# Copies within DRAM in elements of 4 to 5 KB instead of 63 KB, in a decoder step on eight cores

### Which function is being tuned?

```
z  = x @ w_in                                  # conv B, C, h | q, k, v of three head groups | gates
yc = B * causal_depthwise_conv3(C * h)
ya = attention of three groups, (window, dilation) = (128,1), (512,4), (2048,16), merged by their lse
x1 = LN(alpha*x  + (sig(gc) * (yc @ w_conv_out) + sig(ga) * (ya @ w_attn_out)) @ w_o)
x2 = LN(alpha*x1 + relu(x1 @ w_up)^2 @ w_down)
new_kv = kv_all[:, -min(window, w + t_len):]   # sample group: the cache moved up by 8 positions
```

### What does the change do?

The pairs of `COPIES` are given another order of their elements. The flat piece (all its rows are contiguous on both sides) is cut into 16 x i parts of f elements of 4 bytes, with i = 4, 12 or 16 for 120, 504 or 512 rows; these are parts of 3840, 5376 and 4096 bytes. The access pattern's outermost dimension is e, 16 steps of one part; within a step come i parts, each 16 parts further on. Before, the pattern was the plain piece, which is sent as 16 elements of 15 KB for the first cache and of 63 or 64 KB for the others. The same bytes go to the same places, by as many instructions, in the same order on SP, behind the same waits.

```diff
+        def by_parts(a):
+            i = {120: 4, 504: 12, 512: 16}[a.shape[0]]
+            return a.rearrange("r c -> (r c)").rearrange("(i e f) -> e i f", e=16, i=i)
+
         COPIES = []
         for g in range(3):
             W = WIN[g]
             step = min(W - 8, 512)
             for n in range(NSEQ):
                 for r0 in range(0, W - 8, step):
                     nr = min(step, W - 8 - r0)
-                    COPIES.append((kvs_o[g][n, r0:r0 + nr, :], caches[g][n, 8 + r0:8 + r0 + nr, :]))
+                    COPIES.append((by_parts(kvs_o[g][n, r0:r0 + nr, :]), by_parts(caches[g][n, 8 + r0:8 + r0 + nr, :])))
```

### Where does the old version spend its time?

How to read it: one execution, slowest core, us unless ns; L and a number is a source line. 1 busy time by engine, 2 the same in 40 slices (tenths; PEclk the granted TensorE clock), 3 DMA queues, 4 the chain that set the end, 5 groups by cost and what they waited for, 6 DMA issues and landing times.

```text
span 1506.7 us, 22209 instructions; the slowest of 8 cores (1476.6 to 1506.7 us)
## 1 busy us (share of the span) xinstructions
PE 1200.2 (80%) x7246; PEld 622.7 (41%) x7364; DVE 741.4 (49%) x1150; ACT 515.8 (34%) x924; POOL 245.9 (16%) x203
## 2 busy tenths in 40 slices
PE   3787889669985678786859779899999998607994
PEld 2454554345542234343425334444444443203442
DVE  2564658425546443232323488555365362502888
ACT  1253445354542353131322156622412313002442
POOL 4332334300004010110100043200000000000244
PEclk9898999868998789898979989999999998958997
DMA  9968335932854186969655864599999999992112
GB/s 170 180 138 178 108 121 161 191 130 91 164 120 134 56 117 114 150 92 141 88 99 97 224 182 154 100 153 166 169 170 153 162 166 171 160 183 62 57 70 112
DMA packets 62061, 205.50 MB, mean 136 GB/s; under 512 B 6144, under 2 KB 41088, under 8 KB 57216
## 3 DMA queue, kind: packets, MB, share of 16 engines
q1 hardware_dynamic: 20656, 133.53, 35.2%
q0 software_dynamic: 41296, 70.55, 33.6%
HBM read 255.01 MB, written 106.89 MB: 240 GB/s over the span
## 4 chain that ended last, share of the span: by engine, by line
PE 62%; DMA 14%; DVE 8%; ACT 5%; issue 5%; another core or an unknown queue 4%; POOL 1%; DVEq 0%; ACTq 0%; SPq 0%; POOLq 0%
PE ps L577 15%; PE ps L877 15%; PE ps L863 15%; DMA arena<-kc 6%; PE ps L843 3%; DMA arena<-xmt 3%; PE ps L632 3%; PE ps L670 2%; PE ps L774 2%; DMA arena<-rows 2%; PE ps L742 1%; DMA vnew<-arena 1%; PE ps L818 1%; DMA arena<-wqk 1%
## 5 line engine op out<-in xcount | busy, mean ns | idle before, releaser
L577 PE MATMUL ps<-arena 128*128 128x512 bf16 (+2 forms) x1702 | 358.5, 360 | 64.3 <-DMA arena<-xmt 26.7
L863 PE MATMUL ps<-arena 128*128 128x512 bf16 (+1 forms) x1254 | 243.3, 350 | 60.2 <-DMA arena<-wup 57.6
L577 PEld LDWEIGHTS ps<-arena 128*128 128x128 bf16 x1760 | 159.9, 103 | 232.3 <-issue 104.1
L877 PE MATMUL ps<-arena 128*128 128x512 bf16 x1065 | 242.2, 385 | 12.2 <-DMA arena<-wdn 6.7
L1114 ACT ACTIVATE arena<-ps 128x512 f32<-128x512 f32 (+1 forms) x160 | 82.1, 529 | 319.3 <-PE ps L863 318.8
L863 PEld LDWEIGHTS ps<-arena 128*128 128x128 bf16 x1280 | 115.6, 99 | 183.0 <-issue 65.7
L1425 DVE TENSOR_TENSOR arena<-ps,arena 128x512 f32<-128x512 f32 x238 | 163.0, 690 | 45.4 <-DVE arena L1425 24.5
L877 PEld LDWEIGHTS ps<-arena 128*128 128x128 bf16 x1088 | 107.3, 99 | 141.5 <-issue 18.9
L1413 DVE TENSOR_TENSOR arena<-arena 128x512 bf16<-128x512 f32 (+1 forms) x80 | 52.3, 653 | 213.3 <-ACT arena L1114 213.3
L1060 ACT ACTIVATE arena<-ps,arena 128x512 f32<-128x512 f32 (+1 forms) x80 | 49.7, 623 | 190.0 <-PE ps L577 187.9
L1187 DVE TENSOR_REDUCE arena<-ps 128x4 f32<-128x1024 f32 x48 | 58.5, 1218 | 60.6 <-PE ps L670 60.6
(11 more groups left out here) (133 smaller groups left out, 1288.8 us busy)
## 6 DMA issues: line engine op xcount, KB each, us to landing
kv512s<-c SPq DMA_DIRECT2D x16, 1008.0 KB, 6.4
kv2048s<-c SPq DMA_DIRECT2D x16, 1008.0 KB, 42.6
arena<-kc POOLq DMA_DIRECT2D x16, 832.0 KB, 16.1
arena<-vc POOLq DMA_DIRECT2D x16, 832.0 KB, 17.3
arena<-tabs SPq DMA_DIRECT2D x21, 512.0 KB, 5.2
arena<-xm SPq DMA_DIRECT2D x17, 512.0 KB, 4.6
y<-arena SPq DMA_DIRECT2D x17, 512.0 KB, 2.6
arena<-wup POOLq DMA_DIRECT2D x8, 1024.0 KB, 65.5
```

The lines of the kernel that those rows point to most:

```text
L577: m = pe.matmul(ps[B.bank(key)][:, 0:n], w[:, kc, :], xsrc[:, kc, tok], start=(kc == 0), stop=(kc == KC - 1))
L863: m = pe.matmul(ps[B.bank(x)][:, 0:n], wup_t[G % 2][:, kc, fi * 128:(fi + 1) * 128], x1B[bi][:, kc, :], start=(kc == 0), stop=(kc == KC - 1))
L877: m = pe.matmul(ps[B.bank(key)][:, :], hid[G % 2][bi][:, fi, tt % 4 * 128:tt % 4 * 128 + 128], wdn_t[G % 2][:, fi, hf * 512:(hf + 1) * 512 ...
```

### How fast was the old version?

| | us |
|---|---|
| median of 3 runs | 1520.55 |
| lowest, highest | 1518.42, 1532.64 |
| the profiled execution | 1507.79 |
| its span, core 4 (the slowest) | 1506.7 |
| spans of the 8 cores | 1476.6 to 1506.7 |
| busy: PE, DVE, ACT, POOL | 1200.2, 741.4, 515.8, 245.9 |
| DMA queue of SP: bytes, share of the 16 engines' span | 133.53 MB, 35.2% |
| DMA queue of POOL: bytes, share | 70.55 MB, 33.6% |

### Did it help?

New time over old: 0.960, so faster.

The change makes the kernel faster: 1460.76 us, the median of four executions (1452.49 to 1472.49), against 1520.6 before. The ratio is 0.960, with a 95% interval of 0.950 to 0.969. The profiled execution took 1452.5 us where that of before took 1507.8, 55.3 us less.

The account below looks back on a forecast made before the run. Bound: PE waiting for channel-mix weight loads held up by 63 KB copy elements on shared DMA engines. 57.6 + 6.7 + 2.9 - 1 - 7 - 2 = 57.2 us off 1507.8 gives 1450.6, as median 1463; range 1449 to 1477.

Parts of the forecast that it names:

- The bound: Channel mix: PE waits for late weight loads; removing `wup` 7 (57.6 us), `wdn` 5 (6.7) and low clock (2.9) gains 67.2.
- Turns: DMA engines take one element from SP's and POOL's queue in turn, whatever its size, so 63 KB copy elements delay loads.
- throttle: Rival from the trace after: SP's issue blocks, so fewer copies stand in the queue and loads pass; no chance given.
- walk: Rival from the trace after: the 16 engines pass together through one 64 KB window instead of 16 places; no chance given.
- no-change rival: On the shared DMA engines, a turn is the copy's whole share, not one element: time stays 1520 us; 8 in 100.
- count of 26 against 27: Late channel mix: 13 copies make 26 turns per engine while three loads make 27, taken as evidence of alternating elements.
- A load lands after 14.8 us: Channel-mix weight loads beside small copy elements: 2.6 us plus 9 turns of 1.05 + 0.31, instead of 93.9 and 97.7.
- `wdn` 7: 1 us: Last `wdn` load, needed 19 us after issue, lands after 14.8; 1 us loss allowed in case it meets another load.
- The `y` buffers: 7 us: Kernel end: first `y` store lands behind the copies at 1369, ACT waits about 8 us for its buffer; 7 us lost.
- Elements: 2 us: At most 816 copy elements per engine in the full stretch, each costing 2.5 ns extra, delay the end by 2 us.
- SP's blocked issue, `vnew`: nothing: SP stalling on a full queue, and `vnew` in the attention landing behind a copy, were each put at no cost.
- The sum: Whole kernel: gains less losses make 57.2 us on the profiled execution, 1450.6 us, carried over to a 1463 us median.

Follow-up runs that it names:

- run without late copies: Kernel before, with no cache copy issued from the first `d` pass on (about 50 of 96 pieces left out, output incomplete): 1452.53 us, ratio 0.951.
- loads in halves: Kernel before, with 63 KB copies, but each `wup` and `wdn` load sent as two DMAs of half its columns, in 4 KB elements: 1530.35 us, one execution.
- 16 KB run: The changed kernel with copies in 16 KB elements, 4 per engine for each copy, instead of 4 to 5 KB: 1462.46 us, ratio to before 0.959.

### Why was the prediction right, point by point?

- *The bound.* Right. Gross gain 67.2 us predicted, 66.9 in the mean of the cores by the run without late copies. The wait for `wup` 7 went, and the one for `wdn` 5 too. The low clock did not go: the prediction saw no reason for it after 1300, but it comes back after both of the stops that are left, and costs 2.0 and 2.9 us.
- *Turns.* Right as the cause: shown by the sizes (4, 16, 32 and 63 KB), by the loads in halves, and by the fall of throttle and walk. Whether the turn is still one element at 1 KB, the 2 us between the landings at 1 and at 4 KB can't tell. The no-change rival did not come about: the copies' bytes per engine and DMA stayed the same, and the loads landed by the size of the element. With it falls the reading of the Trainium skill (DMA: Bandwidth & Descriptors, section Queues, rings and completion order) by which the 16 small elements of a copy are one packet and one turn. The count of 26 against 27 in the prediction was short; a longer one in the trace before is as good. From 1019, where `wup` 2 lands (972.0 + 47.4), to 1342, where `wdn` 6 does (1236.4 + 106.0), nine loads land, 81 turns, and these 41 copies, 82 turns (the last at 1259.8 + 82.9 = 1342.7):

```profile
L1607 SPq DMA_DIRECT2D kv2048s<-c x41: 509/509/510, 1007.8 to 1259.8; - x41
...
DMA to landing us min/median/max: 18.9/52.6/82.9
```

  That is one copy per 7.9 us. The prediction's 7.05 came from a window whose last copies land some 4 us apart (from 1350.7 on).
- *A load lands after 14.8 us.* This is the step that failed, in size. Medians of `wup` and `wdn`, averaged, are 21.2 us at 1 KB, 23.4 at 4, 28.4 at 16 and 35.9 at 32. The prediction's own prices, with a copy's semaphore write as one of its turns, give 12.8, 14.7, 21.1 and 27.1 (2.6 + 9 x 1.05, and 8.9, 8.5, 7.2 and 6 copy elements of 0.08, 0.31, 1.25 and 2.5 us). So the growth with the size is about as counted, and 7 to 9 us are missing at every size; 6 to 8 with the pace of 7.9 us. (At 32 KB some of them are the load before: loads are issued 29.4 us apart, so it has not landed yet.) Without late copies a load takes 8.3 us. The 11.0 that the prediction took for a lone load are of `wup` 1, which has `wdn` 1 issued 0.6 us behind it and takes 10.3 without late copies too, so the price of 1.05 us was not that of a lone load. What the missing time consists of stays open. It was a near thing: on core 0, where `wup` 7 took longest (22.9 to 27.9 us over the cores), it landed at 1291.7, and PE needed it after one `u` of group 6, at 1294.2. The prediction had 17 us to spare there; 2.5 were left.
- *`wdn` 7: 1 us.* The same error: it lands after 26.2 us, PE needs it after some 18, and waits 8.1 (4.7 to 12.9 over the cores).
- *The `y` buffers: 7 us.* Right in place and, with 2.9 us of low clock in it, in size: ACT waits 14.0 us (predicted 8), and PE loses 7.0. The copies end at 1369.0 (issued 1348.4, 20.6 to landing), 406.0 us after the issue of `wup` 1; the predicted 1366 on core 4 is 401 after it.
- *Elements: 2 us.* At 5 ns the 816 elements cost 4 us at most; the 4 KB rows were the right neighbours, `k2048p` with its 150 ns was not.
- *SP's blocked issue, `vnew`: nothing.* SP did block, and the 16 KB run, without blocking, has the same tail. The chain's `vnew` piece is 21.06 us, against 20.00.
- *The sum.* 57.2 predicted on the profiled execution, 55.3 measured, 1463 against 1460.8. That it came so near is in part luck. In the tail of the two slowest cores the losses were 488.5 - 471.3 = 17.2 us instead of 10; the gross gain of core 4 was a little larger too, 541.7 - 471.3 = 70.4, and 2.0 us came ahead of the tail, where the cores of one execution differ by 29. In the mean of the cores the tail fell by 538.2 - 489.0 = 49.2 us.
- *Two losses or one.* The prediction added `wdn` 7 and `y` as separate terms. On the eight cores after, the span ends 81.0 to 83.2 us after the last copy lands, whatever the wait for `wdn` 7: the core that waits 4.7 us for it waits 21.0 for `y`, the one that waits 12.9 waits 8.2. So what the change still pays is the copies' end, 406.7 us after the issue of `wup` 1 in the mean of the cores, where it was 400.3 before.

### What carries over to other kernels?

Where two DMA queues share engines that are full, look at the size of the elements on each. Here the queue with 63 KB elements held up the other, whose landing times grew from 27 to 106 us over the stage until PE waited. Cut the elements of the transfers that nobody waits for; 16 KB served as well as 4 KB here, and 32 KB just sufficed. Then look at what is issued behind them on the same queue, since that is what waited next here: the stores of `y`.

### What did the runs show of the hardware?

- With both queues backed up, 41 copies of one 63 KB element and a semaphore write, and nine loads of eight elements and one, landed in the same 323 us: the engines took from the two queues in turn.
- An element of a copy within DRAM costs an estimated 5 ns beyond its bytes, from 4 KB to 1 KB (tails 489.0 and 501.7 us, one execution each).
- SP's issue can block on copies in many elements. With 17 turns per copy on an engine it blocked with about six copies under way (landing after 47 us at one per 7.8 us), some 100 turns. With 5 it did not block with up to 13 under way (98 us at one per 7.6 us), some 65. But a fixed limit on the turns is not shown: with 65 per copy it blocked with three to four under way (27.5 us at one per 8.4 us), some 210.
- A load that shares full engines takes 21 us even beside 1 KB elements, and 8.3 us without the copies.
